# Third attention of a two-block transformer: DVE takes the maximum of the step two ahead in front of the weighing of the next step

**Profile.** One profiled execution on the slowest core, in us unless ns is written; L12 is line 12 of the kernel. 1 busy time (PEld: TensorE's weight loads), 2 busy tenths in 40 slices (PEclk: granted clock), 3 DMA queues, 4 the chain that ended last, 5 costly groups with the idle time before them and its releaser, 6 DMA issues.

```text
span 2553.7 us, 30244 instructions
## 1 busy us (share of the span) xinstructions
PE 2514.9 (98%) x11939; PEld 2035.2 (80%) x11939; DVE 1397.9 (55%) x1964; ACT 928.8 (36%) x1350; POOL 62.4 (2%) x75
## 2 busy tenths in 40 slices
PE   8999999999999999999999999999999989999999
PEld 6788888888888877888888888878777557888887
DVE  5556356544555655645654445485654766743433
ACT  5422333322334443123332233445543554422222
POOL 5000000000000000000000000020000000100000
PEclk9999999999999999999999999999999999999999
DMA  4122223434443221222333333222221102222222
GB/s 162 66 83 99 83 99 107 162 129 146 148 148 116 87 83 67 99 91 91 108 135 123 119 110 131 99 85 100 99 100 67 38 29 67 99 99 86 99 95 99
DMA packets 38134, 258.78 MB, mean 101 GB/s; under 512 B 4224, under 2 KB 4480, under 8 KB 7680
## 3 DMA queue, kind: packets, MB, share of 16 engines
q1 hardware_dynamic: 32832, 226.92, 25.7%
q10 hardware_dynamic: 5152, 30.20, 3.3%
q0 software_dynamic: 32, 0.00, 0.0%
HBM read 255.01 MB, written 2.10 MB: 101 GB/s over the span
## 4 chain that ended last, share of the span: by engine, by line
PE 92%; DVE 5%; ACT 2%; issue 1%; DMA 0%; DVEq 0%; ACTq 0%; SPq 0%
PE ps L1956 63%; PE ps L1980 9%; PE ps L2004 5%; PE ps L2175 5%; PE ps L2117 2%; PE ps L2159 1%; PE ps L2138 1%; PE ps L2399 1%; DVE w_lo L1103 1%; DVE small L1278 1%; PE ps L2415 1%; ACT pads L642 1%; DVE pads L1317 1%; PE ps L2215 0%; DVE ps L1276 0%
## 5 line engine op out<-in xcount | busy, mean ns | idle before, releaser
L1103 DVE TENSOR_TENSOR w_lo<-raw,w_hi 128x2048 fp32r<-128x2048 f32 x209 | 479.6, 2295 | 332.4 <-ACT w_hi L558 281.7
L1956 PE MATMUL ps<-a_hi,w_hi 128*128 128x512 f32 x1408 | 550.9, 391 | 1.8 <-DVE qt L1343 1.6
L1956 PE MATMUL ps<-a_hi,w_lo 128*128 128x512 f32 x1408 | 548.3, 389 | 0.0
L1956 PE MATMUL ps<-a_lo,w_hi 128*128 128x512 f32 x1408 | 548.3, 389 | 0.0
L558 ACT ACTIVATE w_hi<-raw 128x2048 fp32r<-128x2048 f32 (+1 forms) x199 | 378.3, 1901 | 408.4 <-PE ps L1956 340.4
L1956 PEld LDWEIGHTS ps<-a_hi,w_hi 128*128 128x128 f32 x1408 | 264.4, 188 | 58.7 <-DVE qt L1343 1.9
L1956 PEld LDWEIGHTS ps<-a_lo,w_hi 128*128 128x128 f32 x1408 | 264.5, 188 | 55.1 <-issue 1.0
L1956 PEld LDWEIGHTS ps<-a_hi,w_lo 128*128 128x128 f32 x1408 | 264.4, 188 | 54.9
L1956 PE MATMUL ps<-f_hi,w_hi 128*128 128x512 f32 x708 | 275.8, 389 | 1.1 <-DVE w_lo L1103 1.1
L1956 PE MATMUL ps<-f_lo,w_hi 128*128 128x512 f32 x708 | 275.7, 389 | 0.0
L1956 PE MATMUL ps<-f_hi,w_lo 128*128 128x512 f32 x708 | 275.6, 389 | 0.0
(11 more groups left out here) (366 smaller groups left out, 3540.2 us busy)
## 6 DMA issues: line engine op xcount, KB each, us to landing
raw<-weights SPq DMA_DIRECT2D x209, 1024.0 KB, 4.9
ada_w<-ada ACTq DMA_DIRECT2D x24, 1024.0 KB, 4.9
h<-x_t SPq DMA_DIRECT2D x4, 512.0 KB, 6.8
merged<-cmp_w SPq DMA_DIRECT2D x2, 1024.0 KB, 5.9
out<-h SPq DMA_DIRECT2D x8, 256.0 KB, 2.3
raw<-weights SPq DMA_DIRECT2D x4, 256.0 KB, 5.4
kt<-c_row ACTq DMA_DIRECT2D x2, 512.0 KB, 3.5
pads<-p_t ACTq DMA_DIRECT2D x2, 512.0 KB, 4.0
```

The source lines that it names most:

```text
L1103: dve.tensor_tensor(w_lo[n % 2][:, w], raw[n % 2][:, w], w_hi[n % 2][:, w].bitcast(F32), ALU.subtract)\
L1956: ins = pe.matmul(dst, a[i], b[j], start=done == 0, stop=done == total - 1)
```

**Starting point.**

| what | value |
|---|---|
| median of 3 runs | 2557.32 us (2554.13 to 2557.37) |
| profiled execution, its own time | 2555.52 us |
| its span | 2553.7 us |
| busy: PE / DVE / ACT | 2514.9 us (98%) / 1397.9 us (55%) / 928.8 us (36%) |
| chain that ended last | PE 92%, DVE 5%, ACT 2% |
| this attention, 1978 to 2123 us: PE / DVE / ACT busy | 129.89 / 95.80 / 75.79 us of 145.00 us |

**Reference program.**

```python
def nsa_attention(...):
    ...
    s_c = jnp.einsum('bsgrd,bngd->bgrsn', qg, kc).astype(f32) * scale
    p_c = jax.nn.softmax(jnp.where(valid_c, s_c, NEG), axis=-1) * valid_c
    o_c = jnp.einsum('bgrsn,bngd->bsgrd', p_c.astype(vc.dtype), vc)
    ...
        s = jnp.where(mask[:, :, None], s, NEG)          # selected blocks, causal
        p = jax.nn.softmax(s.reshape(...), axis=-1).reshape(sh)
        return jnp.einsum('bgrqnl,bgqnld->bqgrd', p.astype(vg.dtype), vg)
    ...
    s_w = jnp.where(mask_w[None, :, None, None], s_w, NEG)   # window
    p_w = jax.nn.softmax(s_w, axis=-1).astype(vb.dtype)
    o_w = jnp.einsum('bcgrqk,bckgd->bcqgrd', p_w, vb).reshape(B, S, G, R, Dh)
    ...
    o = g[..., 0, :] * o_c + g[..., 1, :] * o_s + g[..., 2, :] * o_w
```

**Modification.** In this attention alone, DVE runs `maxes(s + 2)` before `weigh(s + 1)` in each turn of its loop, where it ran behind it. The work, the other attentions, the other engines' order and the part ahead of the loop stay as they are.

```diff
                 for s in range(len(steps) + 2):
+                    if which > DEPTH and s + 2 < len(steps):
+                        maxes(s + 2)
                     if s + 1 < len(steps):
                         weigh(s + 1)
-                    if s + 2 < len(steps):
+                    if which <= DEPTH and s + 2 < len(steps):
                         maxes(s + 2)
                     if s >= 2 and steps[s - 2]["closes"]:
```

**Effect.** About level: a run takes 0.47% more time than it did.

The kernel after took 2569.14 us (median; 2566.22 to 2570.62) against 2557.14 us before: the ratio is 1.0047, 95% interval 1.0037 to 1.0058, so it became slower by 12 us. The profiled execution took 2566.22 us, with a span of 2564.4 us.

The account below looks back on a forecast made before the run. It took a DVE and ACT loop to bound the last attention's wide steps; one wait replaced another, with 1 to 4 us gained against 2 to 5 lost, giving 2558 us, between 2549 and 2568.

Parts of the forecast that it names:

- DVE's wait for the exponentials: Last attention: DVE's wait for ACT's exponentials, 31.1 us in 26 waits, 1.2 us each, would go.
- a wait for the scores of about the same length: Last attention: DVE would instead wait for TensorE's scores, made behind both transposes, 1.5 us in the step shown.
- a wide step takes 4.3 us against 4.2: Wide steps of the last attention: the new chain of waits sums to 4.3 us against 4.2, nothing won.
- the narrow steps at the start of a tile: Last attention: these steps follow TensorE's own work and hold; no size was given.
- the loss where the engines wait for each other in turn: Last attention: DVE and TensorE waiting for each other in turn would cost 2 to 5 us.
- a gain of 1 to 4 us: Last attention: ACT's weight copies and gates no longer delay the weighing, winning 1 to 4 us.
- The way to the other side: TensorE, in the last attention, late to scores in most steps, 0.4 us each: 14 us, 2571 us; chance of slower 0.27.

**Why the prediction was wrong.**

**The main cause.** With the maximum of step s+2 in front of the weighing of step s+1, DVE waits for scores that TensorE makes behind the transposes of step s, and TensorE's next transposes wait for the weighing that now stands behind that maximum. The two engines form a ring, in which DVE can no longer run ahead. The transposes' wait for the weighing rose from 4.7 to 16.0 us, and this attention from 144.07 to 156.14 us, which accounts for the whole loss of 12 us. The run that shows it opens the ring and leaves DVE's order as changed: with the scores made before the transposes, the kernel took 2541.96 us, 0.54% faster than before, and the transposes waited 2.7 us. The same edit with DVE in the old order changed nothing that can be measured (2554.47 against 2556.60 us).

**Right: DVE's wait for the exponentials goes.** It was put at 31.1 us; 0.2 us are left.

**Nearly right: a wait for the scores of about the same length comes.** It was put at 1.5 us a step in place of 1.2; 40.5 us in 26 waits are 1.56 us each. But 26 times the difference is 9.4 us: "about the same length" was most of the loss, and the prediction set it aside because the step that it added up came out even.

**Right for its step: a wide step takes 4.3 us against 4.2.** The new loop, weighing, transposes, scores, mask and maximum, was added up to 4.3 us; it took 4.44 us where the old one took 4.23. One reading in it was wrong without consequence: ACT's two exponentials take 1.24 us (2043.27 to 2044.51 in the kernel before) and not 0.76, which is only the piece of them that lies on the chain.

**Wrong: that the narrow steps at the start of a tile follow TensorE's own work and hold.** This is the step that failed. A tile has, in order, four narrow steps (selected 0, window 0, selected 1, window 1, of 128 and 256 keys), the compressed step of the next tile except in the last, and four wide ones (selected 2 to window 3, of 384 and 512 keys). By the starts of the transposes, added over the four tiles, in us:

| kernel | selected 0 to selected 2 (narrow and compressed) | selected 2 to the end of the tile (wide) | rest of this attention |
|---|---|---|---|
| before | 70.01 | 58.95 | 15.11 |
| after | 80.16 | 59.29 | 16.69 |
| after, with the scores before the transposes | 69.25 | 45.58 | 15.31 |

So 10.15 of the 12.07 us were lost in the steps that were to hold and in the compressed ones behind them, for which the prediction had no term, and 0.34 us in the wide ones, for which the prediction had added up its loop. Opening the ring takes the 10 us back and makes the wide steps 13.4 us shorter than before.

TensorE's own time held where nothing else came in: from the transposes of selected 0 to those of window 0, in the second tile, it took 3.40 us before and 3.39 after. But in the narrow steps the old order let DVE run ahead. Call the time from the start of a step's weighing (of the reciprocals ahead of it) to the start of its transposes the lead. In the second tile it grew before from 1.57 us at selected 0 to 3.75 at window 1, and TensorE drew on it through the compressed step and the first wide one without waiting. After, the lead at window 1 is 0.75 us. From weighing to weighing, selected 0 to window 1, the stretch grew from 8.80 to 12.95 us. In TensorE's intervals of that tile, start to start, the loss lies at selected 1 (3.57 to 4.39 us), the compressed step (4.00 to 5.65), selected 2 (3.19 to 4.44) and the next tile's window 0 (3.71 to 4.55); selected 3 and the next tile's selected 0 won 1.1 and 0.4 us. From selected 1 to the next tile's selected 1 it went from 34.47 to 37.78 us.

The lead alone does not size the loss. The last tile, which has no compressed step, had a lead of 3.57 us at window 1 and lost 0.8 us from selected 0 to selected 2; the first lost 2.2 us there with a lead that never passed 1.92 us in its narrow steps.

The prediction had read its loop off a step in which the lead was already spent (0.83 us), found it balanced, and carried that to all steps. Over a whole tile a step took 3.83 us before (34.47 / 9) and not the 4.2 us of the step that was read, and 4.20 us after (37.78 / 9).

**Mis-sized: the loss where the engines wait for each other in turn.** It was put at 2 to 5 us, against a gain of 1 to 4 us where ACT's copies no longer delay the weighing; the net is a loss of 12 us, and no run shows that gain by itself. Parts of the change show why the loss could not be had by adding steps: the new order at the compressed, narrow and wide steps alone lengthened this attention by 0.55, 4.0 and 3.4 us, 8.0 us together, in one execution each; the compressed turns on top of the other two cost 3.96 us. With the old order at the compressed steps and the new one elsewhere, the lead at window 1 was back at 3.67 us.

**The way to the other side.** The prediction's rival was that TensorE comes late to the scores in most of the steps (there are 36, not 35). Its time, 2571 us, was near the 2569.14 us measured, and TensorE's late scores are half of the ring. What it named as their cause, the products of the gate projection and the application, is not it: they are the same in the run with the scores before the transposes, 2541.96 us. So that it came so near is in part luck.

**What to carry to other kernels.**

When an operation is moved forward on an engine that works in order, ask what it waits for, and then what the operation it overtakes would have released: if the second leads to the first on the other engine, the move closes a ring, and a wait is not removed but turned into lockstep. Read the lead between the engines, and price the change, over a whole period of unequal steps and not by one step: a step where the lead is used up shows the loop's length, but here the steps that build the lead, and the compressed one behind them, lost 10.15 of 12.07 us. Two reorderings can be worth nothing (the scores before the transposes, 0.9993 of the time before) and a loss (the maximum before the weighing, 1.0047) apart and a gain together (0.9946), when each takes away one of two waits that stand side by side.

**What the runs showed of the hardware.**

TensorE counted as busy for 129.89 us of this attention before and for 132.50 us after, with the same instructions. The lines are of the kernel before, of the one after, and of the one after with the scores made before the transposes as well (stretch, its length, busy time and instructions of PE, its weight loads, DVE, ACT and POOL, the granted clock as a share of full, share and GB/s of the DMA):

```profile
1978.00:2123.00 145.00, 129.89 (x911) 82.33 (x909) 95.80 (x232) 75.79 (x225) 0.00 (x0) 0.99 0.09 30
1976.70:2133.60 156.90, 132.50 (x909) 82.38 (x909) 95.37 (x232) 78.42 (x225) 0.00 (x0) 0.98 0.08 28
1979.00:2109.20 130.20, 123.31 (x908) 80.90 (x908) 93.84 (x232) 77.46 (x225) 0.00 (x0) 0.99 0.10 34
```

In the third, at 2541.96 us, it was 123.31 us. So a change of this figure is not a change of work here. The Trainium skill, Perfetto Trace Analysis, section Identifying the Most-Contended Engine, says that matmul busy time is no good measure of the distance to the roofline, since matmuls are pipelined; three different numbers for the same work fit that, and the distance itself no run here shows.

A part of the difference between before and after can be the granted clock. It fell to the 1.2 GHz level for a few us, twice in this attention after and once before. Stretches of 2 us of after, the two lowest and those 4 us ahead of them:

```profile
2002.00:2004.00 2.00, 2.00 (x13) 1.02 (x13) 1.83 (x7) 0.94 (x3) 0.00 (x0) 0.50 0.00 0
2078.00:2080.00 2.00, 2.00 (x15) 1.18 (x15) 1.76 (x9) 1.24 (x4) 0.00 (x0) 0.50 0.00 0
1998.00:2000.00 2.00, 0.41 (x6) 0.19 (x5) 1.84 (x7) 0.45 (x2) 0.00 (x0) 1.00 0.60 147
2074.00:2076.00 2.00, 0.83 (x6) 0.57 (x8) 1.27 (x5) 0.83 (x4) 0.00 (x0) 1.00 0.00 0
```

In both places TensorE had stood idle for more than half of a stretch of 2 us, 4 us ahead of the lowest one. In the kernel before, the stretch 4 us ahead of the lowest one was filled:

```profile
2034.00:2036.00 2.00, 2.00 (x12) 1.22 (x8) 1.30 (x6) 1.70 (x3) 0.00 (x0) 0.52 0.00 0
2030.00:2032.00 2.00, 2.00 (x28) 1.49 (x26) 0.90 (x3) 1.36 (x5) 0.00 (x0) 1.00 0.01 4
```

Added up over such stretches of 2 us, as length times the missing share of the clock, 3.4 us of full clock are missing in this attention after and 1.7 us before. So by this estimate the clock can carry at most some 1.7 us of the 12. That it is not the cause shows in the second tile: after, it ran at the full clock and took 37.78 us from selected 0 to the next tile's selected 0; before, it held the one dip and took 34.38 us. What set the dips off is open.
